# Router of the last prompt tile: logits of unscaled rows, selection tile by tile, first pair's picks turned behind its first chunk

## The chip, the cores and the metric

The kernel runs on one core of a Trainium2 chip. Its time is device microseconds of one launch. "Before" is the kernel as it stood, "after" the one with the change below.

## What is computed

One step of a decoder layer for 256 new prompt tokens (with 16 meta tokens ahead of them) and 8 running sequences of one new token each. The attention and pooling parts give a row of 1024 numbers for each token, `x`. The part that the change touches is the expert layer that follows:

```python
def rmsnorm(x, g):
    y = xf * lax.rsqrt(jnp.mean(xf * xf, axis=-1, keepdims=True) + EPS)
    return (y * g.astype(jnp.float32)).astype(x.dtype)
...
x = x + merged @ w_out
x = x + moe(rmsnorm(x, norm2_g), w_router, b_router, w_gate_up, b_gate_up, w_down, b_down)
...
logits = (t @ w_router + b_router).astype(jnp.float32)
top_v, top_i = lax.top_k(logits, TOP_K)
gates = jax.nn.softmax(top_v, axis=-1)
```

There are 32 experts and each token takes 4. An expert is a product with `w_gate_up` (1024 x 2048), a clamped SwiGLU, and a product with `w_down` (1024 x 1024), all in fp32: 12 MB for each expert, some 400 MB in all.

## The kernel before

Instructions are written by hand for each of the five engines, in blocks of their own, and run in the order written; semaphores make an engine wait (`wait_ge`) for another. On DVE, `link` makes the next instruction wait for the one it is put around.

**Rows.** The tokens stand in three tiles: 0 and 1 with 128 prompt tokens each, 2 with the 8 sample tokens. The last product of the mixer, `project(t, n, bank)` (L785), gives half a tile of `x` at a time; DVE adds it (`add_half`, L1535). The order is tile 0, tile 2, tile 1.

**Router of a tile.** ACT squares the rows and sums them (L1195) and takes the root (L1198); DVE inverts it and writes `h2`, the rows times the inverse root times the gain, with columns put in another order (`scale_rows`, L1546). PE turns `h2` (`turn_h2`, L865) into two banks, ACT and DVE copy one each (`take_h2T`, L1552 on DVE), and PE makes the 32 logits of each row (`logits`, L874). `keep_warm(n)` (L858) issues n products of a constant whose result nobody reads; they are called dummies here.

**Selection.** When the logits of all three tiles are there, DVE adds the bias (L1577), finds the eight largest (L1579), and marks the four chosen in `sel` for all tiles (L1582 to L1592); PE ranks the tokens of each expert (L903), DVE makes the gates and, for the first pair of experts, `pick`, a 0/1 matrix that says which token stands in which slot, and `pickg`, the same with gates (L1616, L1619).

**Pairs of experts.** Two experts are worked on at a time, 16 pairs. `gather` (L919) is the product of `h2` with `pick`; ACT copies it to `xg` (`take_gathered`). Then PE turns `pickg` (L950) and, for pair 0 alone, the gates (L954, L955). The products with `w_gate_up` follow in four steps of two chunks (L965), with the bias behind the first step (L976), then those with `w_down` in two steps (L1017).

**Weights.** They come in 192 chunks of 2 MB, 12 for each pair, through a ring of ten slots. SP issues them in order. Chunks 0 to 8 are loaded as earlier users of their slots finish, chunk 9 after `top_ready`, the first step of the selection; from chunk 10 on, each waits for PE's `chunk_free`, which the last product of a step raises, so chunks 10 and 11 wait for the first step of pair 0:

```python
if i >= NSLOT:
    sp.wait_ge(chunk_free, rounds * 60 + i - NSLOT + 2 - i % 2)
    load(p, c, slot[i % NSLOT], in_chunk[i % NSLOT])
```

## Time and profile before

| | |
|---|---|
| median of 3 runs | 1254.55 us (1254.14 to 1254.93) |
| profiled execution | 1254.82 us, its span 1253.0 us |
| PE busy | 1153.7 us (92%) |
| DVE busy | 325.8 us (26%) |
| ACT busy | 159.5 us (13%) |
| HBM read | 446.76 MB, 358 GB/s over the span |

The span is what the profiler saw from the first to the last instruction; the profiled execution's time holds 1.8 us more around it. Busy shares are means over the whole span. The span has two parts that must be read apart: the mixer and the router until about 325 us, and the pairs of experts behind that, for which the DMA windows matter.

### The profile page before, as it was taken

The numbers are of one execution on the slowest core, as the hardware profiler recorded it, in microseconds if no ns is written. First come the engines' busy times: TensorE is split into PE (matmuls) and PEld (weight loads), VectorE is DVE, ScalarE is ACT, GpSimd is POOL, SyncE is SP. The second block draws the span as 40 slices with busy tenths as digits, with TensorE's granted clock in tenths as the row PEclk, the third lists the DMA queues.
The fourth block names the chain that finished last, engine by engine and source line by source line (L and its number), as shares of the span: only waits on it lengthen the run. The fifth ranks groups of instructions, "written<-read, shape, count | busy, mean of one in ns | idle before, by whom it ended". The sixth has DMA issues, their size and how long they took to land.

```text
span 1253.0 us, 14465 instructions
## 1 busy us (share of the span) xinstructions
PE 1153.7 (92%) x5975; PEld 543.3 (43%) x5975; DVE 325.8 (26%) x573; ACT 159.5 (13%) x316; POOL 39.3 (3%) x62
## 2 busy tenths in 40 slices
PE   5999999999999999999889989898988988898996
PEld 3766767755443443434333433333343434243422
DVE  2244445643221321213031211212121212130213
ACT  2224422212110100101010100000000101010102
POOL 3051100000000000000000000000000000000000
PEclk9999999999999999999999999999999999999999
DMA  9356461368599999999999999999999999999993
GB/s 316 114 199 234 177 197 72 135 239 332 208 428 428 428 427 427 427 429 426 427 428 427 428 427 427 428 427 428 426 427 428 430 426 426 429 427 429 427 428 141
DMA packets 46824, 449.11 MB, mean 358 GB/s; under 512 B 4514, under 2 KB 14286, under 8 KB 21029
## 3 DMA queue, kind: packets, MB, share of 16 engines
q1 hardware_dynamic: 44645, 428.75, 82.3%
q0 software_dynamic: 1792, 18.88, 4.0%
q8 instruction: 49, 0.80, 0.3%
q10 hardware_dynamic: 328, 0.60, 0.2%
q14 instruction: 10, 0.08, 0.0%
HBM read 446.76 MB, written 1.68 MB: 358 GB/s over the span
## 4 chain that ended last, share of the span: by engine, by line
PE 59%; DMA 35%; DVE 2%; ACT 2%; issue 1%; SPq 0%; DVEq 0%; ACTq 0%
DMA arena<-in_w_down 19%; PE ps L965 18%; DMA arena<-in_w_gate_up 15%; PE ps L1017 12%; PE ps L802 5%; PE ps L919 3%; PE ps L641 2%; PE ps L1029 2%; PE ps L785 2%; PE ps L522 1%; PE ps L659 1%; PE ps L568 1%; PE ps L682 1%; ACT arena L1063 1%; DVE arena L1674 1%
## 5 line engine op out<-in xcount | busy, mean ns | idle before, releaser
L965 PE MATMUL ps<-arena 128*64 128x512 f32 x2048 | 463.9, 607 | 54.0 <-DMA arena<-in_w_gate_up 49.1
L965 PEld LDWEIGHTS ps<-arena 128*64 128x64 f32 x2048 | 158.4, 140 | 347.8 <-issue 341.8
L1017 PE MATMUL ps<-arena 128*64 128x512 f32 x1024 | 227.2, 598 | 9.8 <-DMA arena<-in_w_down 5.7
L1063 ACT ACTIVATE arena<-ps 128x512 f32<-128x512 f32 (+11 forms) x177 | 94.6, 554 | 404.3 <-PE ps L1017 218.6
L1017 PEld LDWEIGHTS ps<-arena 128*64 128x64 f32 x1024 | 76.6, 137 | 150.0 <-issue 143.7
L1637 DVE TENSOR_SCALAR arena<-ps 128x512 f32<-128x512 f32 x32 | 22.1, 691 | 456.4 <-PE ps L965 456.4
L1226 ACT ACTIVATE arena<-arena 128x512 f32<-128x512 f32 x32 | 20.2, 630 | 531.5 <-DVE arena L1637 531.5
L1669 DVE SCALAR_TENSOR_TENSOR arena<-arena 72x1024 f32<-72x1024 f32 x15 | 19.2, 1281 | 227.2 <-ACT arena L1063 227.2
L919 PEld LDWEIGHTS ps<-arena 128*128 128x128 f32 x512 | 58.4, 192 | 13.1 <-issue 12.2
L919 PE MATMUL ps<-arena 128*128 128x128 f32 x512 | 61.4, 278 | 0.1
L802 PE MATMUL ps<-arena 128*128 128x264 f32 x256 | 59.6, 387 | 0.0
L802 PEld LDWEIGHTS ps<-arena 128*128 128x128 f32 x256 | 47.6, 190 | 8.2 <-issue 0.6
L1674 DVE TENSOR_TENSOR arena<-arena,ps 128x1024 f32<-128x1024 f32 x30 | 35.3, 1217 | 10.8 <-PE ps L1035 10.8
L1648 DVE TENSOR_TENSOR arena<-arena 128x512 f32<-128x512 f32 x32 | 34.1, 1066 | 1.1
L641 PE MATMUL ps<-arena 128*128 128x128 f32 x256 | 32.6, 275 | 0.6 <-issue 0.6
L1029 PE MATMUL ps<-arena 128*128 128x512 f32 x64 | 31.7, 618 | 0.0
L641 PEld LDWEIGHTS ps<-arena 128*128 128x128 f32 x256 | 27.9, 140 | 5.0 <-issue 4.9
L1035 PE MATMUL ps<-arena 128*128 128x512 f32 x64 | 30.1, 592 | 0.0
L785 PE MATMUL ps<-arena 128*128 128x512 f32 x64 | 28.4, 597 | 0.0
L1512 DVE RECIPROCAL arena<-arena 128x528 f32<-128x528 f32 x8 | 27.6, 3454 | 0.3
L1399 DVE COPY arena<-ps 128x512 f32<-128x512 f32 x32 | 21.5, 688 | 20.6 <-PE ps L641 20.4
L1642 DVE SCALAR_TENSOR_TENSOR arena<-arena 128x512 f32<-128x512 f32 x32 | 22.1, 692 | 1.2
(287 smaller groups left out, 683.0 us busy)
## 6 DMA issues: line engine op xcount, KB each, us to landing
arena<-in_w_gate_up SPq DMA_DIRECT2D x128, 2048.0 KB, 36.4
arena<-in_w_down SPq DMA_DIRECT2D x64, 2048.0 KB, 36.5
arena<-in_w_in SPq DMA_DIRECT2D x8, 1024.0 KB, 9.5
arena<-in_w_out SPq DMA_DIRECT2D x2, 2048.0 KB, 11.7
arena<-in_w_in SPq DMA_DIRECT2D x2, 1088.0 KB, 13.0
arena<-in_w_in SPq DMA_DIRECT2D x1, 2048.0 KB, 25.1
arena<-in_x_prompt SPq DMA_DIRECT2D x3, 512.0 KB
arena<-in_consts SPq DMA_DIRECT2D x1, 1046.5 KB, 8.2
```

The costliest lines, as they stand in the source:

```text
L641: m = nc.tensor.transpose(ps[:, 3 * (s % 2) + k, P * i:P * i + P], key[:, P * k:P * k + P], ident)
L785: m = mm(ps[:, bank, :], mT[:, k, P * t:P * t + P], w_out[n][:, k, :], start=(k == 0), stop=(k == KD - 1))
L802: m = mm(ps[:, 4 + u, 0:TM], w[:, kk, u, P * (h % 2):P * (h % 2) + P], hT[:, kk, META:T], start=(kk == 0), stop=(kk == KD - 1))
L919: m = mm(ps[:, 6 + k // 4, P * (k % 4):P * (k % 4) + P], h2[:, t, P * k:P * k + P], pick[:, t, :, :].rearrange("p u s -> p (u s)"), start= ...
L965: m = mm(ps[SL * e:SL * e + SL, b, :], xg[:, 2 * c + kk, SL * e:SL * e + SL], w[e][:, kk, b, :], start=(c == 0 and kk == 0), stop=(c == 3 ...
L1017: m = mm(ps[SL * e:SL * e + SL, u, :], hidT[:, 4 * c + kk, SL * e:SL * e + SL], w[e][:, kk, u, :], start=(c == 0 and kk == 0), stop=(c == ...
L1029: m = mm(ps[:, 2 + 2 * t, :], pickT[:, t, :], ye[:, 0:512], start=not first, stop=True, skip_group_check=first)
L1035: m = mm(ps[:, 3 + 2 * t, :], pickT[:, t, :], ye[:, 512:D], start=not first, stop=True, skip_group_check=first)
L1063: return act.activation(out, in_, ACT.Copy)
L1512: link(dve.reciprocal(sig[:, :, :], sig[:, :, :]))
L1648: dve.tensor_tensor(hid[:, at_u].rearrange("p (k q) -> p q k", k=4), *natural, ALU.mult).then_inc(hid_ready, 1)
L1674: dve.tensor_tensor(x[:, t, :], x[:, t, :], ps[:, 2 + 2 * t:4 + 2 * t, :].rearrange("p b n -> p (b n)"), ALU.add).then_inc(y_added, 1)
```

## The change

- The rows of tile 1 are multiplied by the gain alone, half by half (`raw_rows`), and turned without the root. The root (`root_of`) is taken beside that and enters the logits of tile 1 afterwards, in the operation that adds the bias. ACT scales `h2` of tile 1 in place once it has been turned (`h2_scaled`), since the gather needs scaled rows; the gather of pair 0 waits for it. ACT's squares of tile 1 go to a place of their own (`junk`).
- The three dummies ahead of the turn of tile 1 are gone; the one behind it, the five behind its logits and the one behind the ranks stay.
- The selection is done for each tile by itself (`chosen`), tiles 0 and 2 as soon as their logits are there, tile 1 last. The logits of tile 1 go to another bank. `top_ready` is raised three times; SP's chunk 9 and ACT's Exp wait for the third.
- ACT copies the gathered rows in two halves (`xg_ready` twice for each pair). In pair 0, PE needs the first half for the first step and turns the picks and the gates behind that step; in the other pairs it waits for both and turns the picks first, as before.

```diff
@@ -393,7 +395,7 @@
             for n in range(2):
                 sp.wait_ge(wo_done, n + 1)
                 load(0, 7 + n, slot[7 + n], in_chunk[7 + n])
-            sp.wait_ge(top_ready, 1)
+            sp.wait_ge(top_ready, NT)
             load(0, 9, slot[9], in_chunk[9])
             refill(0, 0, 0)
             with sp.Fori(0, 2) as g:
@@ -871,7 +873,7 @@
                 pe.wait_ge(h2T_act, j + 1)
                 pe.wait_ge(h2T_dve, j + 1)
                 for k in range(KD):
-                    m = mm(ps[0:ROWS[t], 7, NE * t:NE * t + NE], hT[:, k, P * t:P * t + ROWS[t]], w_rt[:, k, :],
+                    m = mm(ps[0:ROWS[t], 0 if t == 1 else 7, NE * t:NE * t + NE], hT[:, k, P * t:P * t + ROWS[t]], w_rt[:, k, :],
                            start=(k == 0), stop=(k == KD - 1))
                 m.then_inc(pe_logit, 1)
 
@@ -890,7 +892,6 @@
             logits(2, 1)
             pe.wait_ge(x_mid, 6)
             pe.sem_inc(wo_done, 1)
-            keep_warm(3)
             turn_h2(1, 2, (4, 5))
             keep_warm(1)
             logits(1, 2)
@@ -943,18 +944,22 @@
             def pair(n, chunk, extra, ahead, first=False, last=False):
                 if extra:
                     gather(n + 1)
-                pe.wait_ge(xg_ready, n + 1)
-
-                pe.wait_ge(pickg_ready, n + 1)
-                for t in range(QT):
-                    m = nc.tensor.transpose(ps[:, 7, P * t:P * t + P], pickg[:, t, :, :].rearrange("p u s -> p (u s)"),
-                                            ident)
-                if first:
-                    for t in range(NT):
-                        mm(ps[P - NE:P, 4, P * t:P * t + P], gates[:, t, :], ident, start=True, stop=True)
-                    m = mm(ps[:, 4, 4 * P - NE:4 * P], const["fold64"][0:NB, :], gates[0:NB, 2, :], start=True, stop=True)
-                m.then_inc(pe_pick, 1)
-
+                pe.wait_ge(xg_ready, 2 * n + 1)
+
+                def turn_picks():
+                    pe.wait_ge(pickg_ready, n + 1)
+                    for t in range(QT):
+                        m = nc.tensor.transpose(ps[:, 7, P * t:P * t + P], pickg[:, t, :, :].rearrange("p u s -> p (u s)"),
+                                                ident)
+                    if first:
+                        for t in range(NT):
+                            mm(ps[P - NE:P, 4, P * t:P * t + P], gates[:, t, :], ident, start=True, stop=True)
+                        m = mm(ps[:, 4, 4 * P - NE:4 * P], const["fold64"][0:NB, :], gates[0:NB, 2, :], start=True, stop=True)
+                    m.then_inc(pe_pick, 1)
+
+                if not first:
+                    pe.wait_ge(xg_ready, 2 * n + 2)
+                    turn_picks()
                 pe.wait_ge(y_added, 2 * n + 1)
                 for c in range(4):
                     w = [chunk(2 * c + e).rearrange("p (k b n) -> p k b n", k=2, b=4) for e in range(2)]
@@ -970,6 +975,9 @@
                         if c == 3 and j == 3:
                             m.then_inc(pe_gu, 1)
                     if c == 0:
+                        if first:
+                            pe.wait_ge(xg_ready, 2 * n + 2)
+                            turn_picks()
                         pe.wait_ge(in_bias, 80)
                         for b in range(4):
                             q = slice(32 * b, 32 * b + NE)
@@ -1192,20 +1201,24 @@
                     for i, (tt, bb) in enumerate(((0, 0), (2, 2))):
                         take_h2T(tt, i, bb)
                 act.wait_ge(x_mid, (4, 4, 6)[j])
-                act.activation(h2[0:n, t, :], x[0:n, t, :], ACT.Square, accum_out=small[0:n, t:t + 1]
+                act.activation(h2[0:n, t, :] if j < 2 else junk, x[0:n, t, :], ACT.Square, accum_out=small[0:n, t:t + 1]
                                ).then_inc(sumsq, 1)
                 act.wait_ge(meansq, 4 + j)
                 act.activation(small[0:n, 8 + t:9 + t], small[0:n, 4 + t:5 + t], ACT.Sqrt).then_inc(root, 1)
             take_h2T(1, 2, 4)
-            act.wait_ge(top_ready, 1)
+            act.wait_ge(r_ready, 3)
+            act.wait_ge(pe_h2T, 6)
+            act.activation(h2[:, 1, :], h2[:, 1, :], ACT.Copy, scale=small[:, 17:18]).then_inc(h2_scaled, 1)
+            act.wait_ge(top_ready, NT)
             act.activation(rt[:, 1, :, :], rt[:, 0, :, :], ACT.Exp).then_inc(e_top, 1)
 
 
             def take_gathered(count):
                 act.wait_ge(pe_gather, count)
-                copy(xg.rearrange("p k (u s) -> p k u s", u=2)[:, :, :, NB:SL],
-                     ps[:, 6:8, :].rearrange("p b (k u s) -> p (b k) u s", k=4, u=2)[:, :, :, NB:SL]
-                     ).then_inc(xg_ready, 1)
+                for b in range(2):
+                    copy(xg.rearrange("p k (u s) -> p k u s", u=2)[:, 4 * b:4 * b + 4, :, NB:SL],
+                         ps[:, 6 + b, :].rearrange("p (k u s) -> p k u s", k=4, u=2)[:, :, :, NB:SL]
+                         ).then_inc(xg_ready, 1)
 
             def pair(n, extra, ahead, first=False, last=False):
                 if extra:
@@ -1534,6 +1547,20 @@
                 xr = x[0:ROWS[t], t, 512 * n:512 * n + 512]
                 dve.tensor_tensor(xr, xr, ps[0:ROWS[t], bank, :], ALU.add).then_inc(x_mid, 1)
 
+            def raw_rows(n):
+                by_k = h2[:, 1, :].rearrange("p (k q) -> p q k", k=KD)[:, 64 * n:64 * n + 64, :]
+                xr, g = (v.rearrange("p (q k) -> p q k", k=KD) for v in (x[:, 1, 512 * n:512 * n + 512],
+                                                                        norm2_g[:, 512 * n:512 * n + 512]))
+                return dve.tensor_tensor(by_k, xr, g, ALU.mult)
+
+            def root_of(t, j):
+                n = ROWS[t]
+                dve.wait_ge(sumsq, 4 + j)
+                dve.tensor_scalar(small[0:n, 4 + t:5 + t], small[0:n, t:t + 1], 1.0 / D, EPS, ALU.mult, ALU.add
+                                  ).then_inc(meansq, 1)
+                dve.wait_ge(root, 4 + j)
+                return dve.reciprocal(small[0:n, 16 + t:17 + t], small[0:n, 8 + t:9 + t])
+
             def scale_rows(t, j):
                 n = ROWS[t]
                 dve.wait_ge(sumsq, 4 + j)
@@ -1563,33 +1590,44 @@
             scale_rows(0, 0)
             scale_rows(2, 1)
             add_half(1, 0, 4, 5)
+            dve.wait_ge(x_mid, 5)
+            link(raw_rows(0))
             take_h2T(0, 0, 1)
             take_h2T(2, 1, 3)
             add_half(1, 1, 5, 6)
             dve.wait_ge(x_mid, 6)
-            scale_rows(1, 2)
+            raw_rows(1).then_inc(h2_ready, 1)
+            left = small[:, 36:36 + NT]
+
+            def chosen(t):
+
+                n = ROWS[t]
+                lt, seen = lg[0:n, t, :], ps[0:n, 0 if t == 1 else 7, NE * t:NE * t + NE]
+                if t == 1:
+                    link(dve.scalar_tensor_tensor(out=lt, in0=seen, scalar=small[:, 17:18], in1=b_rt, op0=ALU.mult,
+                                                  op1=ALU.add))
+                else:
+                    link(dve.tensor_tensor(lt, seen, b_rt[0:n, :], ALU.add))
+                link(dve.max(top8[:, t, :], lg[:, t, :]))
+                dve.tensor_scalar(rt[:, 0, t, :], lg[:, t, :], top8[:, t, 0:1], None, ALU.subtract).then_inc(top_ready, 1)
+                link(dve.tensor_scalar(rt[:, 3, t, :], lg[:, t, :], top8[:, t, 3:4], None, ALU.is_equal))
+                link(dve.tensor_scalar(rt[:, 2, t, :], lg[:, t, :], top8[:, t, 3:4], None, ALU.is_gt))
+                link(dve.tensor_tensor_scan(sel[:, t, :], rt[:, 3, t, :], rt[:, 3, t, :], 0.0, ALU.add, ALU.max))
+                link(dve.tensor_reduce(left[:, t:t + 1], rt[:, 2, t, :], AX.X, ALU.add))
+                link(dve.tensor_scalar(left[:, t:t + 1], left[:, t:t + 1], -1.0, 4.0, ALU.mult, ALU.add))
+                link(dve.scalar_tensor_tensor(out=sel[:, t, :], in0=sel[:, t, :], scalar=left[:, t:t + 1],
+                                              in1=rt[:, 3, t, :], op0=ALU.is_le, op1=ALU.mult))
+                return dve.tensor_tensor(sel[:, t, :], sel[:, t, :], rt[:, 2, t, :], ALU.add)
+
+            dve.wait_ge(in_router, 32)
+            link(root_of(1, 2))
+            dve.sem_inc(r_ready, 1)
             take_h2T(1, 2, 5)
-
+            dve.wait_ge(pe_logit, 2)
+            link(chosen(0))
+            link(chosen(2))
             dve.wait_ge(pe_logit, NT)
-            dve.wait_ge(in_router, 32)
-            for t in range(NT):
-                n = ROWS[t]
-                link(dve.tensor_tensor(lg[0:n, t, :], ps[0:n, 7, NE * t:NE * t + NE], b_rt[0:n, :], ALU.add))
-            for t in range(NT):
-                link(dve.max(top8[:, t, :], lg[:, t, :]))
-            best = top8[:, :, 0:1].to_broadcast([P, NT, NE])
-            fourth = top8[:, :, 3:4].to_broadcast([P, NT, NE])
-            dve.tensor_tensor(rt[:, 0, :, :], lg, best, ALU.subtract).then_inc(top_ready, 1)
-            link(dve.tensor_tensor(rt[:, 2, :, :], lg, fourth, ALU.is_gt))
-            link(dve.tensor_tensor(rt[:, 3, :, :], lg, fourth, ALU.is_equal))
-            left = small[:, 36:36 + NT]
-            link(dve.tensor_reduce(left, rt[:, 2, :, :], AX.X, ALU.add))
-            link(dve.tensor_scalar(left, left, -1.0, 4.0, ALU.mult, ALU.add))
-            for t in range(NT):
-                link(dve.tensor_tensor_scan(sel[:, t, :], rt[:, 3, t, :], rt[:, 3, t, :], 0.0, ALU.add, ALU.max))
-            link(dve.tensor_tensor(sel, sel, left.unsqueeze(2).to_broadcast([P, NT, NE]), ALU.is_le))
-            link(dve.tensor_tensor(sel, sel, rt[:, 3, :, :], ALU.mult))
-            dve.tensor_tensor(sel, sel, rt[:, 2, :, :], ALU.add).then_inc(sel_ready, 1)
+            chosen(1).then_inc(sel_ready, 1)
             dve.wait_ge(sel_ready, 1)
             dve.wait_ge(e_top, 1)
             link(dve.tensor_tensor(rt[:, 2, :, :], rt[:, 1, :, :], sel, ALU.mult))
```

What stands on PE between the last logits of tile 2 and the ranks. L858 and L860 are the dummies, L865 and L867 the turn, L874 and L876 the logits. Before:

```order
L874 MATMUL ps<-arena 8x32 [waits h2T_dve,h2T_act]
L874 MATMUL ps<-arena 8x32 x7
L858 MATMUL ps<-arena 128x512 [waits x_mid]
L858 MATMUL ps<-arena 128x512 x2
L865 MATMUL ps<-arena 128x128 [waits h2_ready]
L865 MATMUL ps<-arena 128x128 x7
L858 MATMUL ps<-arena 128x512
L874 MATMUL ps<-arena 128x32 [waits h2T_dve,h2T_act]
L874 MATMUL ps<-arena 128x32 x7
L858 MATMUL ps<-arena 128x512 x5
```

After:

```order
L876 MATMUL ps<-arena 8x32 [waits h2T_dve,h2T_act]
L876 MATMUL ps<-arena 8x32 x7
L867 MATMUL ps<-arena 128x128 [waits x_mid,h2_ready]
L867 MATMUL ps<-arena 128x128 x7
L860 MATMUL ps<-arena 128x512
L876 MATMUL ps<-arena 128x32 [waits h2T_dve,h2T_act]
L876 MATMUL ps<-arena 128x32 x7
L860 MATMUL ps<-arena 128x512 x5
```

The three dummies that waited for tile 1's rows (`x_mid`) are gone, and the turn itself carries that wait.

PE from the gather of pair 0 (L919, L920) to the bias products (L976, L984). L965 and L970 are the products with the first two chunks, L950 and L952 the turned picks, the next two lines the turned gates. Before:

```order
L919 MATMUL ps<-arena 128x128 [waits pick_ready]
L919 MATMUL ps<-arena 128x128 x15
L950 MATMUL ps<-arena 128x128 [waits pickg_ready,xg_ready]
L950 MATMUL ps<-arena 128x128
L954 MATMUL ps<-arena 32x128 x3
L955 MATMUL ps<-arena 128x32
L965 MATMUL ps<-arena 64x512 [waits in_chunk1,in_chunk0,y_added]
L965 MATMUL ps<-arena 64x512 x15
L976 MATMUL ps<-arena 128x512 [waits in_bias]
```

After:

```order
L920 MATMUL ps<-arena 128x128 [waits pick_ready,h2_scaled]
L920 MATMUL ps<-arena 128x128 x15
L970 MATMUL ps<-arena 64x512 [waits in_chunk0,in_chunk1,y_added,xg_ready]
L970 MATMUL ps<-arena 64x512 x15
L952 MATMUL ps<-arena 128x128 [waits pickg_ready,xg_ready]
L952 MATMUL ps<-arena 128x128
L956 MATMUL ps<-arena 32x128 x3
L957 MATMUL ps<-arena 128x32
L984 MATMUL ps<-arena 128x512 [waits in_bias]
```

The chunk products have moved ahead of the picks, and the gather has a second wait.

DVE from the last half added (L1535, L1548) on. L1554 is the second raw half, L1579 the copy of the turned rows, L1610 the bias of tile 0 and the rest the first steps of its selection, which repeat for tiles 2 and 1. Before:

```order
L1535 TENSOR_TENSOR arena<-arena,ps 128x512 [waits pe_wo]
L1540 TENSOR_SCALAR arena<-arena 128x1 [waits sumsq,x_mid]
L1543 RECIPROCAL arena<-arena 128x1 [waits root]
L1546 SCALAR_TENSOR_TENSOR arena<-arena 128x128x8 [waits dve_step]
L1552 COPY arena<-ps 128x4x128 [waits pe_h2T]
L1577 TENSOR_TENSOR arena<-ps,arena 128x32 [waits in_router,pe_logit]
L1577 TENSOR_TENSOR arena<-ps,arena 128x32 [waits dve_step]
L1577 TENSOR_TENSOR arena<-ps,arena 8x32 [waits dve_step]
L1579 MAX arena<-arena 128x8 [waits dve_step] x3
L1582 TENSOR_TENSOR arena<-arena 128x96 [waits dve_step]
L1583 TENSOR_TENSOR arena<-arena 128x96
L1584 TENSOR_TENSOR arena<-arena 128x96 [waits dve_step]
```

After:

```order
L1548 TENSOR_TENSOR arena<-arena,ps 128x512 [waits pe_wo]
L1554 TENSOR_TENSOR arena<-arena 128x64x8 [waits x_mid]
L1559 TENSOR_SCALAR arena<-arena 128x1 [waits sumsq,in_router]
L1562 RECIPROCAL arena<-arena 128x1 [waits root]
L1579 COPY arena<-ps 128x4x128 [waits dve_step,pe_h2T]
L1610 TENSOR_TENSOR arena<-ps,arena 128x32 [waits pe_logit]
L1611 MAX arena<-arena 128x8 [waits dve_step]
L1612 TENSOR_SCALAR arena<-arena 128x32 [waits dve_step]
L1613 TENSOR_SCALAR arena<-arena 128x32
L1614 TENSOR_SCALAR arena<-arena 128x32 [waits dve_step]
L1615 SCALAR_TENSOR_TENSOR arena<-arena 128x32 [waits dve_step]
L1616 TENSOR_REDUCE arena<-arena 128x1 [waits dve_step]
```

The copy of the turned rows now follows the root, and the selection of tile 0 needs only the logits of tiles 0 and 2.

## Rows read from the trace of the kernel before

**Rows 1.** The chain that ended last, its end: start us, us, what.
```profile
1192.15 41.18 DMA arena<-in_w_down
...
1233.47 7.09 PE ps L1017 x32
```

**Rows 2.** Four windows: stretch, its length, busy us of each engine (instructions), PE's clock, DMA.
```profile
322.00:333.00 11.00, 9.99 (x55) 4.39 (x58) 0.85 (x2) 3.42 (x6) 0.00 (x0) 1.00 0.00 0
333.00:340.90 7.90, 7.90 (x42) 2.50 (x36) 0.00 (x0) 0.00 (x0) 0.00 (x0) 1.00 0.94 353
333.00:393.00 60.00, 59.26 (x276) 22.80 (x270) 11.29 (x15) 4.25 (x7) 0.00 (x0) 0.97 1.00 419
340.00:1190.00 850.00, 786.33 (x3716) 316.65 (x3714) 168.71 (x224) 63.63 (x105) 0.00 (x0) 0.98 1.01 428
```

**Rows 3.** SP's timeline of DMA issues, three places: start us, us, engine, line, operation.
```profile
332.63 0.81 SPq L373 DMA_DIRECT2D arena<-in_w_down  x2
...
340.90 0.35 SPq L373 DMA_DIRECT2D arena<-in_w_gate_up  x1
...
390.31 0.85 SPq L373 DMA_DIRECT2D arena<-in_w_down  x2
```

**Rows 4.** The chain from the last logits to the first chunk: start us, us, what.
```profile
303.80 2.27 PE ps L874 x32
306.06 2.79 PE ps L858 x6
308.85 0.88 PE ps L865 x8
309.72 0.86 PE ps L858 x2
...
310.60 1.96 PE ps L874 x16
...
316.54 0.27 DVE arena L1592
...
319.16 3.85 PE ps L919 x32
...
323.03 0.93 ACT arena L1063
...
324.00 0.44 PE ps L950 x2
...
325.55 7.02 PE ps L965 x32
```

**Rows 5.** DVE's timeline, the last half added and the last copy.
```profile
303.83 0.69 DVE L1535 TENSOR_TENSOR arena<-arena,ps 128x512 f32<-128x512 f32 x1 [6.60 <-PE ps L785]
...
309.76 0.69 DVE L1552 COPY arena<-ps 128x512 f32<-128x512 f32 x1 [1.33 <-PE ps L865]
```

**Rows 6.** Groups by line and shape: busy us, mean ns of one | idle time before.
```profile
L1648 DVE TENSOR_TENSOR arena<-arena 128x512 f32<-128x512 f32 x32 | 34.1, 1066 | 1.1
...
L1577 DVE TENSOR_TENSOR arena<-ps,arena 128x32 f32<-128x32 f32 x2 | 0.4, 190 | 2.2 <-PE ps L874 2.1
...
L1589 DVE TENSOR_TENSOR_SCAN arena<-arena 128x32 f32<-128x32 f32 x3 | 0.7, 225 | 0.1
...
L1687 DVE TENSOR_SCALAR arena<-arena 72x8 f32<-72x8 f32 x1 | 0.2, 221 | 0.0
...
L1611 DVE TENSOR_SCALAR arena<-arena 128x128 f32<-128x128 f32 x16 | 4.3, 266 | 0.1
...
L1195 ACT ACTIVATE arena<-arena 128x1024 f32<-128x1024 f32 x2 | 2.1, 1057 | 17.4 <-DVE arena L1535 17.4
...
L1063 ACT ACTIVATE arena<-ps 128x480 f32<-128x480 f32 x1 | 0.6, 553 | 0.0
```

**Rows 7.** Two windows in pair 0: PE's clock behind the products on 32 rows.
```profile
366.30:369.90 3.60, 3.60 (x10) 1.40 (x8) 0.00 (x0) 0.00 (x0) 0.00 (x0) 1.00 0.98 419
369.90:373.40 3.50, 3.50 (x11) 1.00 (x11) 0.00 (x0) 0.00 (x0) 0.00 (x0) 0.51 1.01 431
```

5 lines of the change are left out of this document (4 added, 1 removed).

## Prediction

> **What bounds the kernel now.** I read the chain that ended last from its end. In [rows 1] the last long piece is a transfer of down weights that took 41.18 us; behind it stand only the last pair's products and the norm. So the end is set by a landing. The windows of the DMA share tell how far back that holds [rows 2]: from 340 to 1190 us the 16 engines are at 1.01 of their time and move 428 GB/s, with PE waiting beside them; from 322 to 333 us they move nothing. A chunk is 2048 KB, 2.097 MB, so 4.90 us at 428 GB/s. In between stands a release: all ten ring slots are full, and SP issues chunk 10 only when the first pair of chunks is used up. SP's timeline shows this issue at 332.63 [rows 3]. From there 182 chunks, 892 us at that rate, come with no idle time long enough for a window to show, and nothing behind them depends on what PE did before. So the kernel is a router phase that ends with the first `chunk_free` at 332.57, then a stream of fixed length, then a fixed tail. A microsecond taken off before 332.57 is a microsecond off the end, as long as the stream then never runs dry; the same work done after 332.57 costs nothing while chunks are queued.
>
> The chain through the last tile's router [rows 4] is then what to price. PE runs the logits of tiles 0 and 2 to 306.06, three dummy products of 2.79, the turn of tile 1 from 308.85, a dummy, the logits of tile 1 from 310.60 to 312.56; DVE selects until 316.81 (L1592); the gather starts at 319.16; ACT takes it in 0.93; PE turns the picks from 324.00 and starts chunk 0 and 1 at 325.55, which takes 7.02.
>
> **The turn of tile 1: -2.79 us.** Before, the turn waited for the scaled rows, and three dummies covered that wait. Now DVE adds the half (303.83, 0.69, [rows 5]) and multiplies 512 columns by the gain, the other 512 having been done ahead. That operation is not in the trace; the nearest is the 128x512 product with a strided write, L1648, 1.066 us [rows 6]. It ends at 303.83 + 0.69 + 0.03 + 1.07 = 305.62, and PE has logits until 306.06 [rows 4]: covered by 0.44 us, and each microsecond beyond that would be paid. So the turn starts at 306.06. The first raw half stands ahead of two copies that nobody needs before 303.80. The root (Square of 1.057 us, [rows 6], and three small instructions) no longer stands ahead of the turn; it runs beside the turn, before DVE's copy. PE then has the same 0.88 + 0.86 + 1.96 as before with its two hundredths of hand-over, and the logits end at 309.77. ACT's added scaling of h2, 1024 columns, is priced by the same 1.057; it follows ACT's copy near 307.2 and ends near 308.3, eight microseconds before the gather that waits for it. It delays only the Exp table load behind it; Exp is then ready near 309.6 for data that come near 313.
>
> **The selection: +0.43 us back.** Before, 17 DVE instructions on all three tiles followed the logits of the last one. Now 10 instructions are done for each tile, 30 in a row. DVE is free for the first tile after its copy. That copy started 0.91 us after the turn (309.76 against 308.85, [rows 5]), so now at 306.97, and takes 0.69; selection starts at about 307.6. Of the ten, four have a scalar per partition: I price them at 0.235, between the 72x8 one (0.221) and the 128x128 one (0.266); the six others lie between 0.15 and 0.225, 0.19 for the sum product of 32 columns [rows 6]. With hand-overs of 0.02 to 0.03, as the chain shows them [rows 4], that is 4 x 0.235 + 6 x 0.19 + 8 x 0.03 less a little overlap of the two that aren't linked: 2.27 per tile, 6.8 for three. The logits of tile 1 (309.77) come while DVE is still at tile 2 (until 312.1), so DVE, not PE, now sets the end: 314.44 instead of 316.81, 2.36 earlier. Of the 2.79 won on PE, 0.43 is given back. Lower bound: the five dummies behind the last logits, at 0.86 to 0.93 each [rows 4], keep PE until 314.1 or a little later, so an earlier end of the selection pays nothing. Upper bound: 0.02 more on each of 30 is 0.6.
>
> The errata section of the Trainium skill's page "VectorE: DVE Perf Modes" says that Vector work on SBUF pays a fixed cost per instruction, and so advises against many small tiles; it gives 58 cycles plus one for each element at 0.96 GHz. By that figure, as an estimate, 32 elements cost 0.094 us, the thirty 2.8, and the selection would end behind the logits of tile 1 with no queue. The row says 0.19 for 32 and so 6.8. The direction of the rule is right here, its size is half; the row decides.
>
> From the selection's end to the gather nothing changes (gates, rank and picks, 316.81 to 319.16): 316.80 now. SP's chunk 9, which waited for the first step of the selection, now waits for that step of the last tile, near 312.8; before, it landed by 322 [rows 2], and this is no later; its first use is in the down products.
>
> **Gather to first chunk: -1.95 us.** The gather takes its 3.85 [rows 4]. ACT now takes it in two halves, and PE needs only the first, 448 columns; the 480-column copy took 0.553 [rows 6], so 0.53 instead of 0.93: -0.40. The picks' turn between 324.00 and 325.55, 1.55 us, is moved behind the first chunk products: -1.55. So chunk 0 and 1 start at 321.25 instead of 325.55. The sum is -2.36 - 0.40 - 1.55 = -4.3 us, and the first release comes at 328.3.
>
> **What comes back in the stream: +0.4 us.** The turned picks now stand between the first release and the next ones, so all later releases of pair 0, and the first of pair 1, gain only 2.75. Are there enough chunks queued? After 332.63 the windows give 353 GB/s for 333 to 340.9 [rows 2], 2.79 MB where 428 would give 3.38: the flow begins, in effect, at 334.4, 1.75 us after the issue. Two chunks last to 344.2; the next issue stands at 340.90 [rows 3] and flows at 342.65: margin 1.5, which 1.55 just eats. 333 to 393 moves 25.1 MB, twelve chunks; the issue behind pair 1's first release stands at 390.31 and flows at 392.05: margin 0.95. With 1.55 less, the engines run dry for 0.6. That is no more than the nearest rows: if part of the 1.75 overlaps a queue that isn't empty, nothing is lost; at the worst 1.55. I take 0.4. PE is busy for only 786 of the 850 us from 340 to 1190 [rows 2], 8% less than the stream takes, so the margin grows from pair to pair.
>
> **Sum.** -4.3 + 0.4 = -3.9 us. The profiled execution took 1254.82 (span 1253.0 and 1.8 around it), which gives 1250.9; the median of the runs shown is 0.27 lower, 1254.55, and so 1250.6. No change means within 0.2%, 2.5 us, about what can be told apart.
>
> **Rivals.**
> 1. The dummies end last (chance 0.16). The selection is a little cheaper than I priced it and ends before the dummies do; PE then sets the gather, at about 316.3, 2.8 earlier. Against it: four pointer operations at 0.22 or more. Then -4.8 + 0.4, 1250.1. The figure of the Trainium skill's Vector page, as told above, would lead here.
> 2. PE's pace sets pair 1's first release (0.12): the stream runs dry for the whole 1.55. For it: a margin of 0.95 only. Then -2.75, 1251.8.
> 3. PE's clock falls in the late picks (0.04). In pair 0 it stood at 1.00 through 3.6 us of products on 32 rows, then at 0.51 for 3.5 us [rows 7], that is at 1.2 instead of 2.4 GHz, which cost about 1.7. The picks and the bias products, the latter also on 32 rows, now stand together for 2.6 us. One more such fall there would delay the second release, behind rival 2: about -1.0, 1253.5, no change. Against it: the picks alone, in the stretch from 322 to 333, left the clock at 1.00 [rows 2]. The Trainium skill's page "TensorE: Matmul & The Clock Gate" (section on HAM oscillation) tells of falls behind idle gaps; in [rows 7] PE was busy, on few rows, so idle time alone is not what I look at.
> 4. The first release doesn't set the end (0.04): if the stream had slack elsewhere, all of it would be absorbed, 1254.5. Against it: the even 428 GB/s.
> 5. Slower (0.04): the three dummies were what kept PE at 2.4 GHz through the small logits products, and the clock falls from the router to the first chunks. The gather and the first chunk products, 10.9 us at full clock, would take 21.8: -3.9 + 10.9 = +7.0, 1261.6. It decides from 3.9 us lost, two falls as in [rows 7]. Against it: turn and logits follow without idle time, and six dummies stay ahead of the ranks.
>
> **Numbers.** My case has 0.60, between 1249.4 and 1251.4; with rivals 1 and 2 it is 0.88. The range takes these in with the bounds above (30 x 0.02 on DVE, 0 to 1.55 in the stream, 0.4 of spread between runs): 1249.3 to 1252.2. Faster by over 0.2%: 0.88; within 0.2%: rivals 3 and 4, 0.08; slower 0.04.
>
> **What would show it.** PE's turn of tile 1 right behind the logits of tile 2 with no idle time; thirty DVE instructions of 6.8 us ending 4.7 behind the last logits; the first chunk products 4.3 earlier; SP's issue of chunk 10 near 328.3; a dip of the DMA share near 340 or 388; the last landing 3.9 earlier. I would be wrong if the strided product took over 1.5 us, if the pointer operations took 0.3, or if the clock fell between 304 and 328.

## The result, and the profile after

Ten runs of the changed kernel have a median of 1252.26 us (1250.55 to 1254.36), ten of the kernel before on the same chip 1255.26 (1253.60 to 1256.72). The ratio is 0.9976, with a 95% interval of 0.9966 to 0.9985: 3.0 us faster, 1.9 to 4.3. The profiled execution took 1253.21, with a span of 1251.4.

Between two profiled executions the router phase begins at different times, so I lay them side by side at one event: the end of the last product that `project` issues, which is where the logits of tiles 0 and 2 begin. This is 303.80 before [rows 4] and 305.54 after. All "behind the start" times below are counted from there. The later start, 1.74, is no part of the change: 1.37 of it come from a stall at 167 us, and 0.37 stand already at 39 us (the experiment with two dummies).

The chain of waits of the changed kernel, from those logits to the second chunk (start us, us, what), to be held against [rows 4]:

```profile
305.54 2.27 PE ps L876 x32
307.81 1.04 PE ps L867 x8
...
308.87 0.69 DVE arena L1579
...
316.29 0.20 DVE arena L1620
...
318.47 0.34 DVE arena L1654
...
318.95 3.82 PE ps L920 x32
322.79 0.55 ACT arena L1072
323.39 7.09 PE ps L970 x32
330.48 0.37 PE ps L952 x2
...
331.84 1.05 PE ps L984 x6
```

The turn (L867) follows the logits with no idle time; the dummies and the wait that they covered are gone. From 308.87 to 316.49 there is only DVE: the copy of the turned rows, then the thirty selection instructions. The gather starts 13.41 behind the start (318.95 - 305.54) instead of 15.36, the first chunk products 17.85 instead of 21.75, and the first release stands at 24.94 (330.48) instead of 28.77 (332.57, the end of L965's 7.02 in [rows 4]). That is 3.83 us won at the release. The picks (L952 to L957) now stand behind it.

DVE's groups of the selection in the changed kernel, by shape (busy us, mean ns of one | idle before), against the prices taken from [rows 6]:

```profile
L1554 DVE TENSOR_TENSOR arena<-arena 128x512 f32<-128x512 f32 x2 | 2.1, 1062 | 0.1
...
L1612 DVE TENSOR_SCALAR arena<-arena 128x32 f32<-128x32 f32 x3 | 0.7, 242 | 0.1
...
L1618 DVE SCALAR_TENSOR_TENSOR arena<-arena 128x32 f32<-128x32 f32 x3 | 0.8, 252 | 0.1
```

The raw half costs 1.062, where 1.066 was taken. Of the four forms with a scalar per partition these two cost 0.242 and 0.252, where 0.235 was taken; the other two cost 0.235 and 0.241.

PE's timeline at the same place shows how near the five dummies behind the last logits (L860) came to being the end:

```profile
311.49 4.56 PE L860 MATMUL ps<-arena 128*128 128x512 f32 x10
316.63 0.83 PE L904 MATMUL ps<-arena 128*128 128x32 f32 x6 [0.58 <-DVE arena L1620]
```

Their record ends at 316.05 (311.49 + 4.56), the selection at 316.49, and PE then waits for DVE. So 0.44 us less on DVE would have counted, and by these records no more than that with five dummies there.

SP's timeline, two of its DMA issues, against [rows 3]:

```profile
307.27 24.07 SPq L375 DMA_DIRECT2D arena<-in_w_down  x4
...
340.15 0.88 SPq L375 DMA_DIRECT2D arena<-in_w_gate_up  x2
```

The first group ends with the issue behind the first release; the next stands 9.67 behind that release, where before it was 8.33 (340.90 - 332.57). The first release gained the picks' time and the second did not. The windows show what that costs. Length, busy us of PE, PEld, DVE, ACT and POOL, clock, DMA share and GB/s, the changed kernel:

```profile
342.00:344.00 2.00, 2.00 (x12) 0.61 (x10) 0.00 (x0) 0.00 (x0) 0.00 (x0) 1.00 0.90 336
344.00:393.00 49.00, 48.23 (x228) 19.45 (x226) 11.29 (x15) 4.31 (x8) 0.00 (x0) 1.00 1.00 427
```

and the kernel before, the same stretches:

```profile
342.00:344.00 2.00, 2.00 (x12) 0.65 (x10) 0.00 (x0) 0.00 (x0) 0.00 (x0) 1.00 1.00 426
344.00:393.00 49.00, 48.26 (x222) 19.23 (x220) 11.29 (x15) 4.25 (x7) 0.00 (x0) 0.97 1.01 428
```

From 342 to 344 the flow is 336 GB/s where it was 426: 90 over 2 us is 0.18 MB, or 0.42 us at 427. Behind it the engines are full again, and nothing is lost near 388. The end of the chain, as [rows 1]:

```profile
1191.92 39.78 DMA arena<-in_w_down
1231.84 7.09 PE ps L1025 x32
1238.93 1.93 PE ps L1037 x4
```

The products behind the last down products (L1037, they put the last pair's rows back to their tokens; "the last products" from here on) start 933.39 behind the start; before, the same products stood at 1240.56, 936.76 behind it. From them to the end of the chain it is 10.25 or 10.26 us in all thirteen profiles, so nothing is won or lost there. So the change is worth 3.37 us in the two profiles at equal start: 3.83 at the release, 0.46 lost in the stream.

### The profile page after: what moved, and what is told of

The parts are those of the page before. It is cut to its first block, busy times and chain, and to the rows that moved or that the text cites. A ratio compares the mean times of both kernels' runs of the same rounds, so it can differ in the third digit from the quotient of the medians.

```text
span 1251.4 us, 14487 instructions
## 1 busy us (share of the span) xinstructions
PE 1154.6 (92%) x5969; PEld 543.8 (43%) x5969; DVE 328.4 (26%) x587; ACT 161.7 (13%) x333; POOL 39.4 (3%) x62
## 4 chain that ended last, share of the span: by engine, by line
PE 58%; DMA 35%; DVE 3%; ACT 2%; issue 1%; SPq 0%; DVEq 0%; ACTq 0%
DMA arena<-in_w_gate_up 18%; PE ps L970 18%; DMA arena<-in_w_down 16%; PE ps L1025 12%; PE ps L804 5%; PE ps L920 4%; PE ps L643 2%; PE ps L787 2%; PE ps L1037 2%; PE ps L524 1%; PE ps L684 1%; PE ps L661 1%; PE ps L570 1%; ACT arena L1072 1%; PE ps L620 1%
## 5 line engine op out<-in xcount | busy, mean ns | idle before, releaser
L970 PE MATMUL ps<-arena 128*64 128x512 f32 x2048 | 466.9, 611 | 51.5 <-DMA arena<-in_w_gate_up 45.9
L970 PEld LDWEIGHTS ps<-arena 128*64 128x64 f32 x2048 | 159.0, 140 | 347.7 <-issue 340.9
L1072 ACT ACTIVATE arena<-ps 128x512 f32<-128x512 f32 (+10 forms) x193 | 95.7, 523 | 408.0 <-PE ps L1025 216.8
L920 PEld LDWEIGHTS ps<-arena 128*128 128x128 f32 x512 | 58.4, 192 | 13.2 <-issue 13.2
L920 PE MATMUL ps<-arena 128*128 128x128 f32 x512 | 61.4, 278 | 0.2 <-DVE arena L1654 0.2
L1037 PE MATMUL ps<-arena 128*128 128x512 f32 x64 | 31.7, 618 | 0.0
```

Of the source, the lines that this page charges most:

```text
L920: m = mm(ps[:, 6 + k // 4, P * (k % 4):P * (k % 4) + P], h2[:, t, P * k:P * k + P], pick[:, t, :, :].rearrange("p u s -> p (u s)"), start= ...
L970: m = mm(ps[SL * e:SL * e + SL, b, :], xg[:, 2 * c + kk, SL * e:SL * e + SL], w[e][:, kk, b, :], start=(c == 0 and kk == 0), stop=(c == 3 ...
L1037: m = mm(ps[:, 2 + 2 * t, :], pickT[:, t, :], ye[:, 0:512], start=not first, stop=True, skip_group_check=first)
L1072: return act.activation(out, in_, ACT.Copy)
```

## The experiments

**One half of the change alone.** `e1_router` is the router's part without the picks' part, `e2_picks` the other way round. Of e1, against the kernel before (the raw rows and the selection as in the changed kernel; the head of the pair and the gathered copy unchanged):

```diff
             logits(2, 1)
             pe.wait_ge(x_mid, 6)
             pe.sem_inc(wo_done, 1)
-            keep_warm(3)
             turn_h2(1, 2, (4, 5))
...
+            pe.wait_ge(h2_scaled, 1)
             gather(1)
```

Of e2, against the kernel before:

```diff
-                pe.wait_ge(xg_ready, n + 1)
-
-                pe.wait_ge(pickg_ready, n + 1)
...
+                pe.wait_ge(xg_ready, 2 * n + 1)
...
+                if not first:
+                    pe.wait_ge(xg_ready, 2 * n + 2)
+                    turn_picks()
...
                     if c == 0:
+                        if first:
+                            pe.wait_ge(xg_ready, 2 * n + 2)
+                            turn_picks()
                         pe.wait_ge(in_bias, 80)
```

> Router part alone: raw rows, root beside them, selection tile by tile, three dummies gone; picks and the gathered copy as before. Parts theory (the change is a sum of two independent parts, each read from the last half-tile product to the first expert product): that distance falls from 21.75 us to 19.8 (selection 2.05 earlier, a second wait at the gather 0.1 later), the time from the first release to the last landing stays at 900.8, total -1.95 us. Rival (the router part brings the whole gain, the late picks only move time into the stream): -3.0 or more. Rival (DVE's queue eats the router gain): under -1.

> Late picks and the gathered copy in halves alone; router as before. Parts theory: the distance from the last half-tile product to the first expert product falls from 21.75 to 19.8 us (0.40 of the copy, 1.55 of picks), and 0.45 comes back between the first release and the last landing (901.2 instead of 900.8), with a dip of the DMA share near ten microseconds after the first release; total -1.5 us. Rival (stream loss is the whole 1.55): -0.4. Rival (no loss in the stream): -1.95, landing distance unchanged at 900.8.

e1 has a median of 1253.24 (11 runs; ratio 0.9986, 0.9977 to 0.9994), e2 1253.20 (12 runs; 0.9981, 0.9973 to 0.9990); the kernel before 1255.27 (30 runs) on that chip. Four pieces of the chain of e1:

```profile
303.54 2.27 PE ps L876 x32
...
316.95 3.82 PE ps L920 x32
...
323.31 7.02 PE ps L966 x32
...
1238.35 1.93 PE ps L1030 x4
```

and of e2:

```profile
306.50 2.27 PE ps L874 x32
...
321.87 3.85 PE ps L919 x32
...
326.34 7.09 PE ps L969 x32
...
1241.96 1.93 PE ps L1036 x4
```

In e1 the gather starts at 13.41 behind the start, as in the whole change, and from the gather to the first chunk it is 6.36, as before (6.39). In e2 the gather starts at 15.37, as before, and the first chunk 4.47 later (4.44 in the whole). So the two parts touch different stretches and add up: the last products start at 934.81 in e1 (1.95 earlier than before) and at 935.46 in e2 (1.30 earlier), in sum 3.25, against 3.37 for both at once. The medians (2.0 and 2.1 below the kernel before, 3.0 for both) don't add up like that, but with intervals of about 1 us on each they can't decide it. The loss in the stream belongs to the picks: from the release to the last products it is 907.99 before, 908.02 in e1's profile, 908.53 in e2's, and 908.45 in the whole.

**Two dummies ahead of the fall at 167 us.** The changed kernel's profile has a fall of PE's clock long before the router. Its window in the changed kernel:

```profile
166.00:170.00 4.00, 3.31 (x35) 1.40 (x33) 1.40 (x5) 0.60 (x1) 0.00 (x0) 0.57 0.00 0
```

and the same window of the kernel before:

```profile
166.00:170.00 4.00, 3.00 (x36) 1.40 (x36) 1.18 (x4) 1.30 (x3) 0.00 (x0) 1.00 0.12 8
```

The granted clock is 0.57 on average there, against 1.00: most of the stretch stood at 1.2 instead of 2.4 GHz. PE's timeline of the changed kernel shows what stood ahead of it (the brackets hold the idle time before the piece, and what ended it):

```profile
165.60 0.66 PE L675 MATMUL ps<-arena 128*128 128x128 f32 x4 [1.79 <-ACT arena L1125]
166.94 3.33 PE L684 MATMUL ps<-arena 128*32 128x256 f32 x32 [0.69 <-ACT arena L1072]
```

PE was idle for 1.79 and then 0.69 us. The kernel before has the same two gaps (1.78 and 0.69) and kept its clock. In `e3_after_fill` two products of the identity, which nobody reads, stand in the first of these gaps of the changed kernel; in `e4_before_fill` the same two stand in the kernel before:

```diff
                 batch(3 * i + 4, 1, i + 2, None)
+            for _ in range(2):
+                mm(ps[:, 3, :], ident, ident.unsqueeze(1).to_broadcast([P, 4, P]), start=True, stop=True)
             turn_probs(NB - 1, False)
```

> The changed kernel with two dummy products of 0.87 us put into PE's idle time of 1.8 us behind the last sequence's scores, near 163 us, long before the change. Clock theory (the changed kernel's profile lost 1.74 us to a fall of PE's clock at 167 us that the profile of before does not have, and such falls make most of the spread between runs): no fall near 167, a median near 1250.5, a spread of all runs under 1.5 us instead of 3.8, and a ratio to the kernel before near 0.996. Rival (the spread comes from elsewhere, or the fall does not depend on that idle time): median and spread as for the changed kernel, 1252.3 and over 3 us.

> The kernel before with the same two dummies near 163 us. Clock theory: a median near 1254, spread under 1.5 us, 3.4 us over the changed kernel with dummies. Rival (the difference of the two kernels without clock falls is the whole 3.9 that was forecast): 3.9 or more between the two; rival (falls hit the changed kernel more, and there is nothing to find here): no change against before.

e3 has 1251.21 (7 runs, six of them within 1250.98 to 1251.95; ratio to the kernel before 0.9971, 0.9960 to 0.9982), e4 1254.64 (11 runs; 0.9995, 0.9986 to 1.0004). PE's timeline of e3 shows the two dummies (L716, shown as four records) and the same products behind them at 1.94 instead of 3.33 us:

```profile
162.93 1.99 PE L716 MATMUL ps<-arena 128*128 128x512 f32 x4
...
166.12 1.94 PE L684 MATMUL ps<-arena 128*32 128x256 f32 x32 [0.69 <-ACT arena L1074]
```

Its window has the full clock:

```profile
166.00:170.00 4.00, 3.39 (x39) 1.81 (x40) 0.90 (x3) 0.84 (x3) 0.00 (x0) 1.00 0.17 18
```

Over all profiles: of the seven kernels without the two dummies (before, after, e1, e2, e5, e6, e8) four show a fall there (after, e2, e5, e6); of the six with them (e3, e4, and e7, e9, e10, e11 below) none. The stall is a matter of the single execution, and both kernels can have it: e2 differs from the kernel before only behind this place.

What it costs is read from an event ahead of it, the products at 39 us, before and after:

```profile
38.71 3.99 PE L528 MATMUL ps<-arena 128*64 128x280 f32 x16
39.08 3.99 PE L530 MATMUL ps<-arena 128*64 128x280 f32 x16
```

From there to the start of the logits it is 265.06 to 265.09 us in the nine profiles without the fall and 266.46 to 266.53 in the four with it: 1.4 us, and nothing more. The other part of the spread stands ahead: the products at 39 us start between 37.77 (e4) and 39.97 (e2), as the row of products in front of them (L522, L524 in the changed kernel) starts at 21.0 to 22.0 and takes 16.6 to 18.1 us. What lengthens that row isn't shown.

With the stall filled the two medians are 3.43 us apart, and their profiles 3.0 behind the start (936.57 for e4, 933.53 for e3). Without the fill the medians are 3.0 apart, which would fit a stall that the changed kernel met more often in its ten runs; with intervals of about 1 us on each side that isn't shown.

The theory expected more of the fill than came: a spread under 1.5 us. The seven runs of e3 spread over 2.5, with one at 1253.51, the eleven of e4 over 2.1, and e4's interval holds 1. So the fall at 167 us is a part of the spread and not all of it.

**What the terms could still give.** Three edits of the changed kernel, one for each term that came out too large or was lost. `e5_gates` turns the gates of tiles 0 and 1 ahead of the first chunk, while PE waits for ACT's half copy, and so takes two of the late products away:

```diff
                     if first:
-                        for t in range(NT):
+                        for t in range(2, NT):
                             mm(ps[P - NE:P, 4, P * t:P * t + P], gates[:, t, :], ident, start=True, stop=True)
...
             gather(1)
+            pe.wait_ge(pickg_ready, 1)
+            for t in range(2):
+                mm(ps[P - NE:P, 4, P * t:P * t + P], gates[:, t, :], ident, start=True, stop=True)
             pair(0, ring(0, 0), False, True, first=True)
```

`e6_joint` selects tiles 0 and 2 in one row of 14 instructions instead of two rows of 10, and has one dummy less behind the last logits:

```diff
             logits(1, 2)
-            keep_warm(5)
+            keep_warm(4)
             pe.wait_ge(h2T_dve, 3)
...
-            link(chosen(0))
-            link(chosen(2))
+            link(chosen_both())
```

`e8_wait` moves PE's wait for the scaled rows away from the gather, ahead of its wait for the selection, where it costs no time of its own:

```diff
             pe.wait_ge(h2T_dve, 3)
-
+            pe.wait_ge(h2_scaled, 1)
             pe.wait_ge(sel_ready, 1)
...
-            pe.wait_ge(h2_scaled, 1)
             gather(1)
```

> The changed kernel, with the gates of tiles 0 and 1 turned by PE between the gather and the first expert product, where PE waits 0.63 us for the first copied half; 0.5 us less then stands behind the first step. Stream theory (the 0.46 us lost between the first release and the last landing is the ring running dry because the late turn delays the second release): the first expert product still starts 17.85 to 17.9 us behind the last half-tile product, the second release comes 0.5 earlier, the dip of the DMA share goes, the landing distance falls from 901.2 to 900.8, total -0.4 against the changed kernel. Rival (the loss is the stream's own and not the late turn's): distance still 901.2, total unchanged.

> The changed kernel with tiles 0 and 2 selected together, in 14 DVE instructions instead of 20, tile 1 still by itself, and four dummies instead of five behind its logits so that PE is not later than DVE. Queue theory (DVE's queue of three selections sets the gather): selection ends 1.2 to 1.3 us earlier, the first expert product starts 16.6 us behind the last half-tile product instead of 17.85, total -1.2 against the changed kernel. Rival (PE's logits and dummies set it just as well): no more than -0.5.

> The changed kernel, with PE's wait for the scaled rows moved from in front of the gather to in front of the ranks, where it has long been satisfied. Wait theory (a second wait in front of the gather costs the 0.1 us by which the gather starts later behind the picks than before): 2.36 us from the selection's end to the gather instead of 2.46. Rival (something else delays it): 2.46.

e5 has 1251.42 (8 runs; 0.9970, 0.9960 to 0.9981), e6 1251.45 (5 runs; 0.9964, 0.9951 to 0.9978), e8 1253.66 in its one run; the kernel before 1254.99 (14 runs) on that chip. Of e5, from the chain, and its SP issue:

```profile
305.49 2.27 PE ps L876 x32
...
323.35 7.09 PE ps L970 x32
...
1238.66 1.93 PE ps L1037 x4
```

```profile
339.67 0.88 SPq L375 DMA_DIRECT2D arena<-in_w_gate_up  x2
```

The first chunk starts at 17.86 as in the changed kernel (17.85), the second issue 9.23 behind the release (330.44) instead of 9.67, and the last products start 933.17 behind the start instead of 933.39: 0.22 comes back, half of what was expected. By itself that is no more than two profiles of one stream differ by; over all profiles but e8's it holds. From the release to the last products it is 907.80 to 908.13 in the four without late picks (before, e1, e4, e11), 908.45 to 908.59 in the five with all of them late (after, e2, e3, e6, e9), and 908.09 to 908.27 in the three with two gates ahead (e5, and e7 and e10 below). Of e6:

```profile
305.51 2.27 PE ps L876 x32
...
317.65 3.82 PE ps L920 x32
...
322.09 7.09 PE ps L970 x32
...
1237.68 1.93 PE ps L1037 x4
```

The gather starts at 12.14 instead of 13.41, and the last products at 932.17: 1.27 won at the gather, 1.22 at the end. The dummy that went is 0.86 to 0.93 us [rows 4], and with PE as the last one no more than that could have been won, so DVE's row of selections set the gather in the changed kernel. With all five dummies left, only 0.44 of the 1.27 could have counted. Of e8:

```profile
303.82 2.27 PE ps L876 x32
...
317.14 3.85 PE ps L920 x32
```

The gather starts at 13.32, 0.09 earlier, so the second wait in front of it cost about that; at the first chunk 0.05 of it is left (17.80 to 17.85). Yet the last products start 2.2 us later behind the start than in the changed kernel (935.57 to 933.39). The windows of e8 show where that went:

```profile
366.00:374.00 8.00, 8.00 (x20) 2.21 (x20) 0.00 (x0) 0.00 (x0) 0.00 (x0) 0.57 1.00 428
...
391.00:392.00 1.00, 1.00 (x6) 0.29 (x4) 0.00 (x0) 0.00 (x0) 0.00 (x0) 1.00 0.68 246
```

PE's clock stood at 0.57 for 8 us in pair 0, twice as long as in [rows 7], releases came late, and the DMA engines ran dry in several places, most near 391, at a share of 0.68. That is one profile, and whether the moved wait has a part in it isn't shown; the next kernel has the same wait, and in its profile neither a fall of that length nor that loss.

**All of it together.** `e7_all` is the changed kernel with e3's dummies and the edits of e5, e6 and e8.

> All together: tiles 0 and 2 selected together, two gates turned in PE's wait, the wait for scaled rows moved, and the two dummies near 163 us. If the parts add: first expert product 16.5 us behind the last half-tile product, landing distance 900.8, 5.2 us less than the kernel before at an equal start, and a median near 1249.5 with a spread under 1.5 us. Rival (a part takes back another's gain, such as the ring running dry for longer since the release comes earlier): 1250.5 or more.

e7 has 1250.36 (5 runs, 1249.30 to 1250.58; ratio 0.9957, 0.9944 to 0.9971). That is 4.6 us less than the median of the kernel before on that chip. Its interval still touches that of the changed kernel (0.9966 to 0.9985), so the lead over that one rests on the chain:

```profile
303.48 2.27 PE ps L878 x32
...
315.52 3.85 PE ps L922 x32
...
319.99 7.09 PE ps L972 x32
...
1235.35 1.93 PE ps L1039 x4
```

The gather starts at 12.04 (1.27 for the joint selection and 0.1 for the wait, as in e6 and e8), the last products at 931.87, 4.9 earlier than before. Expected were 5.2 and a median near 1249.5: the first chunk came as worked out (16.51 behind the start, 16.5 expected), 0.28 was lost in the stream (908.27 against 907.99), and the median lies 0.9 above, close to the rival's 1250.5.

**The falls in pair 0.** Of the ten profiles so far, six (before, e2, e4, e6, e7, e8) show a fall of the clock in pair 0 as in [rows 7]; it follows the products on 32 rows (b_down), which stand in a row there. `e9_mix`, `e10_all_mix` and `e11_before_mix` put one of these behind every second chunk product of that place instead, in e3, e7 and e4:

```diff
                         pe.wait_ge(hid_ready, 2 * n + 2)
-                        for t in range(2):
-                            for u in range(2):
-                                mm(ps[:, 2 + 2 * t + u, :], gatesT[:, t, :], b_down[:, 512 * u:512 * u + 512],
-                                   start=True, stop=False, skip_group_check=True)
...
+                        if first and c == 1 and j % 2 == 0:
+                            tt, uu = j // 4, j // 2 % 2
+                            mm(ps[:, 2 + 2 * tt + uu, :], gatesT[:, tt, :], b_down[:, 512 * uu:512 * uu + 512],
+                               start=True, stop=False, skip_group_check=True)
```

> The changed kernel with the dummies near 163 us, and with the four products on 32 rows of pair 0 (the down bias) put one by one between the chunk products of the last step instead of ahead of them in a row. Clock-in-pair-0 theory (falls at 366 to 374 us follow those products in a row; one of them is borne by the ring, a longer one, as in the run with the moved wait, costs the changed kernel 2.2 us because the late turn has used up the margin): no fall there, pair 1's first release 3.4 or more behind the last fall-free one at worst, landing distance at or under the 908.4 us of the changed kernel, no run far above the others, median 1251.0 or less. Rival (falls there cost nothing, the run with the moved wait lost its time elsewhere): same median and the same outliers as with the dummies alone, 1251.2 with one at 1253.5.

> All parts together (joint selection of tiles 0 and 2, two gates in PE's wait, moved wait, dummies near 163 us) with the products on 32 rows put between the others as well. If falls in pair 0 still cost something there: median 1249.5, 0.8 under the run without this. If they cost nothing: 1250.3, unchanged.

> The kernel before with the dummies near 163 us and the same rearrangement of the products on 32 rows. Margin theory (before, the ring has 0.95 us to spare at pair 1's first release with a fall in pair 0, so a fall is free): same as with the dummies alone, 1254.6 within 0.4, and 3.4 to 3.6 over the changed kernel treated alike. Rival (falls in pair 0 cost the kernel before as much): 0.5 to 1.5 less.

e9 has 1252.04 (6 runs; 0.9969, 0.9956 to 0.9981), e10 1250.62 (5 runs; 0.9959, 0.9945 to 0.9972), e11 1255.11 (11 runs; 1.0001, 0.9992 to 1.0010), the kernel before 1254.87 (16 runs) on that chip. None of the three profiles shows the fall. The window behind these products in e4:

```profile
370.00:375.00 5.00, 5.00 (x22) 1.47 (x20) 0.00 (x0) 0.60 (x1) 0.00 (x0) 0.80 1.00 426
```

and of e11:

```profile
370.00:375.00 5.00, 5.00 (x18) 1.27 (x19) 0.00 (x0) 0.60 (x1) 0.00 (x0) 1.00 1.02 436
```

No kernel became faster by it: for e9 1251.0 or less was expected, and 1252.04 came; its rival, no change against e3, had 1251.2. The stream behind the release stays as it was (908.59 us to the last products in e3's profile and in e9's); e9's profiled execution is 1.40 us longer than e3's, and its start stands 1.40 later (304.72 and 303.32), so that is the spread of the first products again. One such fall costs nothing that shows: in e4's window the DMA share stays at 1.00 through it, and e4 is no slower than e11 (ratios 0.9995 and 1.0001). Treated alike, e9 and e11 are 3.1 us apart by their medians and 3.36 by their profiles (933.53 and 936.89 behind the start); 3.4 to 3.6 was expected.

## Why the prediction came out as it did

**The mechanism held.** The end is set by the first release and a stream of fixed length: what e1, e2, e6 and e7 won at the first release (1.98, 1.84, 5.10 and 5.17) came back at the last products to within 0.6 us (1.95, 1.30, 4.59 and 4.89). e8, with its long fall, is the exception: 3.88 at the release, 1.19 at the end. The turn starts right behind the logits of tile 2, with the raw half done 0.44 ahead of it, as worked out. "-1.95 us" from gather to first chunk came as forecast (4.44 us instead of 6.39). "+0.4 us" for the stream measured 0.46, but in another place, and so partly by luck: the working had the second issue near 342 just covered and the engines dry for 0.6 behind pair 1, and the loss came at the second issue alone.

**Where it was wrong.** The time was 1252.26, not 1250.6; the upper bound 1252.2 lay just under it. The steps that failed are sizes: the selection, the stretch behind it, and the median and spread that the sum was tied to.

- "the selection's end 2.36 earlier" was mis-sized. It ends 10.95 behind the start (316.49 - 305.54), where 10.64 was worked out (314.44 - 303.80). 0.18 of this stands in front of it, most of it at the copy: it starts 1.06 behind the turn, not 0.91, since the turn took 1.04 and not 0.88. 0.13 is the selection itself, 6.93 us and not 6.8.
- "From the selection's end to the gather nothing changes" failed: it is 2.46 instead of 2.36. The gather got a second wait, and without it the gather came 0.09 earlier (e8; 0.10 in e7 against e6).
- The first chunk products take 7.09 us where 7.02 stood, in every kernel with the late picks; the prediction had no term for this.
- So "-4.3" is 3.83 measured (0.31 + 0.10 + 0.07 less), and "-3.9" is 3.37 by the two profiles; between e3 and e4 it is 3.04 by theirs and 3.43 by the medians.
- "0.4 of spread between runs" was read off three runs that lay within 0.8 us. Ten runs of either kernel spread over 3.1 and 3.8 us, and the kernel before has a median of 1255.26 in them, 0.71 above the 1254.55 to which the sum was tied. 0.71 and 0.53 from the terms make 1.24 of the 1.66 us missed; the other 0.4 is the difference between 3.0 in the medians and 3.4 in the profiles, which lies within the interval.

**The rivals.** "The dummies end last" was 0.44 us away: the dummies end at 316.05, DVE at 316.49. At the forecast price DVE would still have ended 0.13 behind them (10.64 against 10.51 behind the start). The errata section of the Trainium skill's page "VectorE: DVE Perf Modes" would have led to that rival with the 58 cycles and one per element of its table, 0.094 us for 32 elements as an estimate. The same section says that this row puts the time of a single operation too low, and gives (N + 151) cycles for an fp32 `tensor_tensor`, an estimate of 0.19 us for 32 elements. The changed kernel's group agrees with that:

```profile
L1620 DVE TENSOR_TENSOR arena<-arena 128x32 f32<-128x32 f32 x3 | 0.6, 191 | 0.1
```

So "its size is half", in the prediction, holds of the table's row and not of the whole section. Its direction, that fewer and larger instructions win, e6 bears out: six instructions less, on twice the columns, gave 1.27 us with one dummy less.

"PE's pace at pair 1" did not come: the share is 1.00 from 344 to 393. Its margin of 0.95 had been read from a profile with a fall of the clock in pair 0 [rows 7]. The changed kernel's profile has none, so the issue behind pair 1's first release stands at 387.92, 82.38 behind the start, where it was 86.51: 4.13 earlier and not 2.75. That was luck of the one execution; in e6, which has such a fall and the late picks, nothing more was lost (908.50 to 908.45). "The clock falls in the late picks" did not happen in the changed kernel, nor did the slower rival (the clock falls from router to first chunks): the granted clock is 1.00 in its windows from 300 to 345, and the turn and the gather took 1.04 and 3.82 us, where 0.88 and 3.85 stood [rows 4]. What rival 3 priced, a late release in pair 0, is what e8's one profile shows, at 2.2 us and by a longer fall than [rows 7].

## What to carry to other kernels

When a transfer queue sets the end, find the release that starts it; microseconds ahead of it count in full, and every one that is only moved behind it has to be checked against the next release's margin. Before a row of small dependent instructions is split by tile, multiply: thirty at 0.23 us took the place of dummies as what PE waits for, and joining two tiles, with one dummy less, gave back 1.27. A gain of 0.3% can't be tied to three runs: hold two profiles together at a common event, and take the spread from many runs.

## What the runs showed of the hardware

- Two short idle gaps of PE (1.79 and 0.69 us) were followed in four of seven profiles by about half the clock, at a cost of 1.4 us in all (3.33 instead of 1.94 for the next products); with the first gap filled this was in none of six. The section on HAM oscillation of the Trainium skill's page "TensorE: Matmul & The Clock Gate" tells of falls behind idle gaps; four profiles here agree, and three kept the full clock behind the same gaps.
- In pair 0 the clock falls while PE is busy all the time (5.00 of 5.00 us in e4's window, at 0.80), in six of ten profiles with the 32-row products in a row, and in none of three with these mixed among full ones. Three are few, so it isn't shown that the mixing keeps the falls away; but idle time isn't all that precedes a fall.
- One fall of 3.5 us in a stream bound by transfers costs nothing that shows; in e8, with 0.57 over 8 us, 2.2 us were lost (one profile). How often the long one comes stays open.
- Of the spread between executions, the profiles show two sources: the fall at 167 us (1.4 us, or not) and the first products (their end between 37.77 and 39.97). What lengthens the first products stays open.
